# Summing the sample rows' expert results on GpSimd instead of VectorE

### What is the reference?

```python
for i in range(DEPTH):                       # 2 layers
    np_in, ns_in = rms_norm(hp, norm1[i]), rms_norm(hs, norm1[i])
    if i % 2 == 0:
        mp, _ = chunk_spatial_gating(np_in, ...)
        ms, v_rows = chunk_spatial_gating(ns_in, ...)
    else:
        ...                                  # QKV, rotary, block-sparse attention, output product
    hp, hs = hp + mp, hs + ms
    hp = hp + hier_moe(rms_norm(hp, norm2[i]), ...)   # top-1 group, top-2 experts in it
    hs = hs + hier_moe(rms_norm(hs, norm2[i]), ...)
return hp, hs, ...                           # and the new keys, values and gate rows
```

### What was edited?

GpSimd gets a function `few_rows` behind the expert stage of both layers, which adds the second results and the residual to the 32 sample rows; VectorE adds only the two prompt chunks. What waited for the first of VectorE's three sums (ScalarE's square, VectorE's scaling, SyncE's weight load and the store of the sample rows) waits for GpSimd's signal `few_sum`. The order in which VectorE works is otherwise kept. The output stores signal `rows_out`, on which the stores of keys, values and gate rows already count, instead of a semaphore of their own, so that one wait stands at the end.

```diff
@@ sync
             for u in (0, 2, 1, 3):
                 if u == 1:
-                    sp.wait_ge(S["yt"], NT)
+                    sp.wait_ge(S["yt"], CH)
+                    sp.wait_ge(S["few_sum"], 2)
                 load(w_qkv_at[u], w_qkv[:, :, u * HALF:(u + 1) * HALF], s_home[QKV_HOME[u]][0])
...
-            sp.wait_ge(S["y_sum"], 1)
-            sp.dma_start(o["ys"]..., tokbuf[0:TSA, CH, :]).then_inc(S["y_out"], 16)
+            sp.wait_ge(S["few_sum"], 4)
+            sp.dma_start(o["ys"]..., tokbuf[0:TSA, CH, :]).then_inc(S["rows_out"], 16)
             for c in range(CH):
-                sp.wait_ge(S["y_sum"], c + 2)
-                sp.dma_start(o["yp"]..., tokbuf[:, c, :]).then_inc(S["y_out"], 16)
-            sp.wait_ge(S["y_out"], 16 * NT)
-            sp.wait_ge(S["rows_out"], 80)
+                sp.wait_ge(S["y_sum"], c + 1)
+                sp.dma_start(o["yp"]..., tokbuf[:, c, :]).then_inc(S["rows_out"], 16)
+            sp.wait_ge(S["rows_out"], 80 + 16 * NT)
@@ gpsimd
+            def few_rows(l):
+                pool.wait_ge(S["xrows_sb"], 2 * NT * (l + 1))
+                pool.wait_ge(s_yb[CH], 32 * (l + 1))
+                pool.tensor_tensor(tokbuf[0:TSA, CH, :], tokbuf[0:TSA, CH, :], y_second[0:TSA, CH, :], ALU.add).then_inc(S["few_sum"], 1)
+                pool.wait_ge(S["few_sum"], 2 * l + 1)
+                pool.tensor_tensor(tokbuf[0:TSA, CH, :], tokbuf[0:TSA, CH, :], x_rows[CH][0:TSA, :], ALU.add).then_inc(S["few_sum"], 1)
             experts(0)
+            few_rows(0)
             pool.memset(q_pad[0], 0.0).then_inc(S["q_set"], 1)
...
             experts(1)
+            few_rows(1)
@@ scalar
             for i, c in enumerate(BACK_ORDER):
-                act.wait_ge(S["yt"], i + 1)
+                if i == 0:
+                    act.wait_ge(S["few_sum"], 2)
+                else:
+                    act.wait_ge(S["yt"], i)
                 act.activation(y_squares[0:n, c, :], tokbuf[0:n, c, :], ACT.Square, ...)
@@ vector
             def back_scale(i):
                 dve.wait_ge(S["rooted"], 3 + i + 1)
-                dve.wait_ge(S["yt"], i + 1)
+                if i == 0:
+                    dve.wait_ge(S["few_sum"], 2)
+                else:
+                    dve.wait_ge(S["yt"], i)
...
-            back_sum(0)
             back_sum(1)
             back_scale(0)
             back_sum(2)
             back_scale(1)
             back_scale(2)
...
-            for c in BACK_ORDER:
+            for c in range(CH):
                 m = tok[c][1]
                 dve.wait_ge(s_yb[c], 4 * 16)
```

More of the change, by code:

```diff
@@ L281, in hybrid_step @@
             kt kt_dve kt_act sc sn dbias dexp dnorm dpt dpt_act dpt_dve pv pv_sb new_v o_sb ot q_set
-            y_sum y_out held""".split()
+            y_sum few_sum held""".split()
         S = {n: sem("s_" + n) for n in names}
@@ L599, in _ @@
             experts(1)
-            sp.wait_ge(S["y_sum"], 1)
-            sp.dma_start(o["ys"].rearrange("b t d -> (b t) d"), tokbuf[0:TSA, CH, :]).then_inc(S["y_out"], 16)
+            sp.wait_ge(S["few_sum"], 4)
+            sp.dma_start(o["ys"].rearrange("b t d -> (b t) d"), tokbuf[0:TSA, CH, :]).then_inc(S["rows_out"], 16)
             for c in range(CH):
-                sp.wait_ge(S["y_sum"], c + 2)
-                sp.dma_start(o["yp"].rearrange("a (c p) d -> p (a c) d", p=P)[:, c, :], tokbuf[:, c, :]).then_inc(S["y_out"], 16)
-            sp.wait_ge(S["y_out"], 16 * NT)
-            sp.wait_ge(S["rows_out"], 80)
+                sp.wait_ge(S["y_sum"], c + 1)
+                sp.dma_start(o["yp"].rearrange("a (c p) d -> p (a c) d", p=P)[:, c, :], tokbuf[:, c, :]).then_inc(S["rows_out"], 16)
+            sp.wait_ge(S["rows_out"], 80 + 16 * NT)
         @block.gpsimd
@@ L1266, in back_sum @@
                 chain.link(dve.tensor_tensor(tokbuf[0:m, c, :], tokbuf[0:m, c, :], y_second[0:m, c, :], ALU.add))
-                if i == 0:
+                if i == 1:
                     dve.wait_ge(S["xrows_sb"], 2 * NT)
```

### What did one profiled run look like?

One profiled execution on the slowest core, in us unless ns is written; L12 is line 12 of the kernel. 1 busy time (PEld: TensorE's weight loads), 2 busy tenths in 40 slices (PEclk: granted clock), 3 DMA queues, 4 the chain that ended last, 5 costly groups with the idle time before them and its releaser, 6 DMA issues. The chain is left out here.

```text
span 667.0 us, 11373 instructions
## 1 busy us (share of the span) xinstructions
PE 606.6 (91%) x4137; PEld 414.2 (62%) x4137; DVE 274.4 (41%) x827; ACT 144.8 (22%) x325; POOL 117.2 (18%) x175
## 2 busy tenths in 40 slices
PE   9999999998999998599999999885999699999860
PEld 8777787765656565476666776574776455555430
DVE  3121331165443422725775777440014454433224
ACT  4212110170111111321111554421017111111100
POOL 1000000001323232005222312230000122323210
PEclk9999999998999999799999999999899799999985
DMA  8988016088999990999323776889948879999345
GB/s 314 337 301 335 1 46 278 4 339 327 387 410 407 412 363 35 346 387 355 126 68 123 260 249 215 259 300 394 415 160 314 344 291 411 407 412 410 139 179 213
DMA packets 63093, 184.61 MB, mean 277 GB/s; under 512 B 12366, under 2 KB 13056, under 8 KB 59326
## 3 DMA queue, kind: packets, MB, share of 16 engines
q1 hardware_dynamic: 51294, 153.17, 60.7%
q0 software_dynamic: 10400, 26.00, 11.1%
q10 hardware_dynamic: 1344, 4.72, 1.8%
HBM read 178.45 MB, written 13.50 MB: 288 GB/s over the span
## 5 line engine op out<-in xcount | busy, mean ns | idle before, releaser
L1447 PE MATMUL PS<-hT,half_b 128*128 128x288 f32 x384 | 100.5, 418 | 3.3 <-DMA half_b<-in_b_w_o 3.3
L1447 PEld LDWEIGHTS PS<-hT,half_b 128*128 128x128 f32 x384 | 73.6, 195 | 25.7 <-issue 4.8
L634 POOL DMA_INDIRECT zT<-h_rows,where x33 | 34.1, 1033 | 233.2 <-DMA h_rows<-tokbuf 203.5
L1447 PE MATMUL PS<-hT,half_a 128*128 128x288 f32 x256 | 66.4, 413 | 0.0
L639 POOL DMA_INDIRECT y_rows<-zT,where x33 | 33.4, 1013 | 150.5 <-ACT zT L810 145.5
L1447 PEld LDWEIGHTS PS<-hT,half_a 128*128 128x128 f32 x256 | 47.3, 190 | 16.8 <-DVE zT L1293 2.8
L1576 PE MATMUL PS<-ew_in,zT 128*64 128x256 f32 x416 | 50.4, 398 | 4.2 <-DMA ew_in<-in_moe_w_up 2.9
L1144 DVE COPY zT<-PS 128x128 f32<-128x128 f32 x33 | 9.6, 292 | 107.4 <-PE PS L1587 101.8
L1576 PEld LDWEIGHTS PS<-ew_in,zT 128*64 128x64 f32 x416 | 33.2, 144 | 23.0 <-issue 11.3
L810 ACT COPY zT<-PS 128x512 f32<-128x512 f32 x33 | 19.3, 585 | 95.5 <-PE PS L1598 95.5
L1074 DVE TENSOR_SCALAR zT<-lanes,slots 128x128 bf16<-128x128 bf16 (+1 forms) x222 | 38.7, 247 | 1.8 <-DVE slots L1177 1.3
(11 more groups left out here) (332 smaller groups left out, 929.1 us busy)
## 6 DMA issues: line engine op xcount, KB each, us to landing
ew_in<-in_moe_w_gate SPq DMA_DIRECT2D x13, 1024.0 KB, 12.7
ew_in<-in_moe_w_up SPq DMA_DIRECT2D x13, 1024.0 KB, 15.4
ew_down<-in_moe_w_down SPq DMA_DIRECT2D x13, 1024.0 KB, 16.2
half_b<-in_moe_w_gate SPq DMA_DIRECT2D x6, 1024.0 KB
half_b<-in_moe_w_up SPq DMA_DIRECT2D x6, 1024.0 KB
half_b<-in_moe_w_down SPq DMA_DIRECT2D x6, 1024.0 KB, 10.7
half_a<-in_moe_w_gate SPq DMA_DIRECT2D x6, 1024.0 KB, 12.4
half_a<-in_moe_w_up SPq DMA_DIRECT2D x6, 1024.0 KB, 13.8
```

The lines of the kernel that those rows point to most:

```text
L634: pool.indirect_dma_start(out=x_slots[:, u, :], out_offset=None, in_=h_dram.rearrange("t (h n) -> (t h) n", h=2), in_offset=bass.IndirectO ...
L1447: mm = pe.matmul(PS[:, bank, 0:T], w[:, k, col:col + P], src[:, k, :], start=(k == 0), stop=(k == KT - 1))
```

### What were the times without the change?

| What | from the profile |
|---|---|
| span of the profiled execution; its own time | 667.0 us; 668.72 us |
| PE, DVE, ACT, POOL busy | 91%, 41%, 22%, 18% |
| layer 0: sample sum (DVE) | 270.37 to 272.83 us |
| layer 0: square, readout and root of the sample rows (ACT) | 272.93 to 274.40 us |
| layer 0: chunk 0's sum, chunk 1's sum (DVE) | 273.11 to 275.59, 276.36 to 278.83 us |
| layer 0: last half of the QKV weights, issue | 278.85 us |
| layer 1: sample sum (DVE) | 656.41 to 658.87 us |
| layer 1: chunk 0's sum, chunk 1's sum (DVE) | 659.08 to 661.56, 661.48 to 663.96 us |
| layer 1: stores of the two prompt chunks, issues (SP) | 661.59 to 664.32 us |

### What was predicted before the run?

The prediction took the kernel as bound, where changed, by a chain through memory and three engines; with nothing gained on VectorE, layer 0's 1.4 us slip carried in full to the end gave 673.2 us, range 670.6 to 675.8.

### Did it help?

New time over old: 1.0088, so slower.

The changed kernel takes 677.23 us (median of 13 runs, 674.36 to 679.61), the kernel before 670.67 us in the same session (13 runs, 667.06 to 674.63). The ratio is 1.0088, 95% interval 1.0067 to 1.0109: slower by 5.9 us (4.5 to 7.3; the two medians differ by 6.6). The profiled execution has a span of 676.4 us against 667.0.

What follows compares the result with a forecast made beforehand.

Steps and rivals of the forecast that it cites:

- That taking work off VectorE frees nothing: Both layers: chunk 0's sum starts on its DMA, so removing the two sample additions from VectorE gains nothing.
- The size of GpSimd's additions: Sample sums on GpSimd: an estimated 2.4 us per 1,024-element addition, against VectorE's 1.21.
- The slip in layer 0 (1.4 us forecast): Layer 0: later sample root delays sample scaling, chunk 1's sum, transposes and last QKV weight loads by 1.4 us.
- the strongest way to slower: If both engines can't add together, GpSimd's second addition waits 2.5 us; slip 3.9 us, last stores slightly later, 676.2 us.
- That in layer 1 the stores hardly move: Layer 1: GpSimd ends near 661.3 us, before chunk 0's sum at 661.56, so the stores hardly move.
- The merged store signal: Program end: merging the signal removes one final wait, a few hundredths of a microsecond.

### Why was the prediction wrong?

The forecast was 673.2 us, or 1.4 us more, with 82 in 100 for a change of less than 0.5%; measured was 5.9 us more, 677.23 us.

**That taking work off VectorE frees nothing** was right. The sum of the first 128 prompt rows (chunk 0) waited for its transfer before, and does so now: in layer 1 it starts 6.16 us after the issue of the loads, 6.13 before.

**The size of GpSimd's additions**, estimated from its smaller ones, was right: 2.33 us measured, 2.4 estimated.

**The slip in layer 0 (1.4 us forecast)**, by which the sample rows' square root comes later from the slower GpSimd, was mis-sized: the normalised rows come 2.3 us later. The forecast let VectorE add chunk 0 at its own speed while GpSimd added beside it. In fact that addition stood still until GpSimd's was through, 3.36 us instead of 1.23. With GpSimd's sums in layer 0 alone the kernel was slower by 0.52% (0.27 to 0.76), and there the square root of the sample rows was ready 0.7 us before VectorE got to it. So by the trace some 1.6 of the 2.3 us are the longer chain that was forecast, and 0.7 the stretched addition that was left out. The collision had been named as the strongest way to slower, at 676.2 us, but the wrong way round: GpSimd was to wait for VectorE. The engine that started first kept going, and that was GpSimd, 0.05 us ahead; the one that paid was VectorE, which is on the path. That 676.2 lies near the measured time is luck: it was made of 3.9 us in layer 0 and 0.4 at the last stores, where the runs show 2.3 and 3.0.

**That in layer 1 the stores hardly move** is the step that failed. The forecast left out a term at the program's end: it asked only when the sum of the sample rows would be ready, 661.3 us, before the prompt sums, and did not ask when GpSimd itself would be finished with the program. GpSimd closes with a drain (an instruction that each engine has among its last) that takes 8.65 us even where it did nothing but wait. Before, it began at 652.7 us, as soon as the scatters had landed, and was hidden under the loads and sums. Behind the added sums it ended at 676.24 us, 1.1 us after SyncE was ready, and the program ended with it. With the sums in layer 1 alone the kernel was slower by 0.55% (0.33 to 0.78). Leaving VectorE every sum and only letting GpSimd wait for the last one cost 0.99% (0.69 to 1.29). VectorE's stretched addition is also in layer 1 (3.14 us, the last sum 1.95 us later), but it lies under the drain: from the end of GpSimd's last addition alone, 667.53 us, plus the 8.7 us, comes the end that was measured. A shorter drain would not have made the step right: SyncE was ready 15.8 us after the issue of the loads, 13.85 before, so the stores themselves moved by 1.9 us.

So the main causes are two. In layer 0 the slower GpSimd additions lengthen the sample rows' chain, and VectorE's addition stands beside them (2.3 us together); in layer 1 GpSimd's drain moves to the end of the program (3.0 us). Both make 5.3 us, inside the measured 4.5 to 7.3. The two halves of the change run alone cost 0.52% and 0.55%, 1.07% together; the whole costs 0.88%, which agrees within the intervals.

**The merged store signal** was taken as a few hundredths of a microsecond, and no effect is measurable: alone, 0.07% (-0.20 to 0.33).

The two profiled spans differ by 9.4 us, more than the medians. Of that 2.75 us are products of the last expert that ran at a lower clock in the changed kernel's profile. They ran as slowly in the profile of the kernel that had only the merged signal, whose time is that of the kernel before, so they don't need the change.

### What carries over to other kernels?

Before work is moved to an engine that looks idle, look at what that engine still has to do when its own part is over: its closing drain can be several microseconds long (GpSimd's here 8.65), and its last instruction sets when that can end. That two additions are on two engines doesn't mean that they run side by side: look for a row beside which the other engine's same instruction got longer, and if the two must overlap, let the one off the path start second. And a wait at the program's end that names an engine long done is a sign to list the closing instructions one by one; the profile's chain of work that ended last stopped at VectorE's last sum here and did not show the drain.

### What did the runs show of the hardware?

- GpSimd's closing drain took 8.645 us in the kernel before, 8.647 after a mere wait, and ended 8.7 us after GpSimd's last addition (667.53 to 676.24). Those of the others in the kernel before: ScalarE 0.15 us, SyncE 0.007. What the drain does in that time no run shows, nor whether it is as long in a kernel whose GpSimd issues no transfers.
- An instruction that stands still for another engine is recorded as running: 3.36 us of which 2.28 ran beside GpSimd's addition. Busy time hides such a wait; the mean of its group shows it (2,284 ns against 1,216).
- Fills of 32x1024 on GpSimd took 0.94 us each and left VectorE's additions beside them at 1.23. Copies of the same size took 1.03 us when first, then 2.01 to 2.03, with VectorE's additions at 1.94 to 2.09: the two engines took turns, one instruction each.
- The last expert's 32 products took 5.00 to 6.51 us in kernels with the same TensorE program there, and 3.67 behind idle products. The granted clock over them averaged 0.56 in the changed kernel, near the lower of the levels of 1.2 and 2.4 GHz, 0.71 in the kernel before, and 1.00 behind idle products. Without these TensorE had waited for weights just before, 3.78 us in the changed kernel and 2.93 in the kernel before; but behind a wait of 2.94 us, with only the signal merged, they took 6.51, so the length of the wait alone doesn't tell the slow cases from the others.
